# Half-chunk signals, half splits and a moved transpose in the expert loop of a two-layer decoder

## The edit

TensorE signals each half chunk (`mhalf_used`, two counts a chunk). ScalarE copies each chunk in two halves, each behind its own count. At a job's end the transposes of the last block and of the next rows come between the two halves of the down projection of block 5, where they stood behind both; `GATHER_AFTER` goes from chunk 39 to chunk 38. The split of a job's third chunk moves from the end of the job before (for the first job, from ahead of the loop) to the head of its own job, so that no split is made behind the last job. ScalarE's table load is made once ahead of the loop.

```diff
@@ -203,7 +203,7 @@
         slot_full = [ctx.enter_context(nc.semaphore(f"slot_full{s}")) for s in range(RING)]
         chunk_used = ctx.enter_context(nc.semaphore("chunk_used"))
         mslot_full = [ctx.enter_context(nc.semaphore(f"expert_slot_full{s}")) for s in range(MRING)]
-        mchunk_used = ctx.enter_context(nc.semaphore("expert_chunk_used"))
+        mhalf_used = ctx.enter_context(nc.semaphore("expert_half_chunk_used"))
         groups = {}
 
 
@@ -325,7 +325,7 @@
         gate_after = {last_chunk(fb, "w3"): fb for fb in range(NFB)}
         turn_after = {last_chunk(fb + 1, "w1"): fb for fb in range(NFB - 1)}
         FIRST_DOWN = last_chunk(0, "w2") - 1
-        GATHER_AFTER = NC - 3
+        GATHER_AFTER = last_chunk(NFB - 2, "w2") - 1
 
         N_PARAM = 9
         ZERO_FROM = 6
@@ -808,7 +808,8 @@
                         k, w = 4 * half + i, slice(512 * i, 512 * i + 512)
                         ins = three(b[:, :], h_hi[:, k, :], h_lo[:, k, :], w_hi[:, c % SPLITS, w],
                                     w_lo[:, c % SPLITS, w], k == 0, k == KD - 1)
-                    ins.then_inc(mchunk_used, 1)
+                        if i % 2:
+                            ins.then_inc(mhalf_used, 1)
 
             def turn(j, fb):
                 pe.wait_ge(ev("g_ready"), 7 * j + fb + 1)
@@ -816,9 +817,9 @@
                     ins = nc.tensor.transpose(bank[4][:, P * i:P * i + P], g_e[:, fb % 2, P * i:P * i + P], ident)
                 ins.then_inc(ev("turned"), 1)
 
-            def down(j, fb):
+            def down(j, fb, halves=(0, 1)):
                 pe.wait_ge(ev("turn_split"), 7 * j + fb + 1)
-                for half in range(2):
+                for half in halves:
                     c = 2 * order.index((fb, "w2")) + half
                     pe.wait_ge(ev("split_lo"), NC * j + c + 1)
                     for i in range(2):
@@ -849,10 +850,12 @@
                     if fb:
                         turn(j, fb - 1)
                     up(j, fb, "w3")
-                    if fb:
+                    if 0 < fb < NFB - 1:
                         down(j, fb - 1)
+                down(j, NFB - 2, (0,))
                 turn(j, NFB - 1)
                 turn_rows(j)
+                down(j, NFB - 2, (1,))
                 down(j, NFB - 1)
             pe.wait_ge(ev("selg_ready"), 1)
             for t in range(RT):
@@ -1107,7 +1110,7 @@
                 step(g.tensor_scalar(y_rows[i], y_rows[i], gates[c][:, t:t + 1], None, ALU.mult))
                 step(g.tensor_tensor(racc[:, t, :], racc[:, t, :], y_rows[i], ALU.add))
             pool.sem_inc(ev("combined"), 1)
-            for c in range(SPLITS):
+            for c in range(SPLITS - 1):
                 pool.wait_ge(mslot_full[c], 16 * (NC // MRING) * n_jobs)
                 pool.sem_inc(mslot_full[c], 16)
 
@@ -1382,10 +1385,13 @@
                                      ).then_inc(ev("token_squares"), 1)
                 token_rstd(t, 1, "token_squares", "token_rstd_first")
 
-            def split_hi(j, m):
-
-                act.wait_ge(mslot_full[m % MRING], 16 * ((NC // MRING) * j + m // MRING + 1))
-                copy(w_hi[:, m % SPLITS, :], mslot(m)).then_inc(ev("split_hi"), 1)
+            def split_hi(j, m, halves=(0, 1)):
+
+                if 0 in halves:
+                    act.wait_ge(mslot_full[m % MRING], 16 * ((NC // MRING) * j + m // MRING + 1))
+                for half in halves:
+                    w = slice(half * HALF // 2, (half + 1) * HALF // 2)
+                    copy(w_hi[:, m % SPLITS, w], mslot(m)[:, w]).then_inc(ev("split_hi"), 1)
 
             tokens_out(0, 0)
             split_hi(0, 0)
@@ -1399,7 +1405,6 @@
             tokens_out(1, 1)
             tokens_turned(1, 1)
             token_norm(1)
-            split_hi(0, 2)
             act.wait_ge(ev("margin"), 1)
             nc.scalar.activation(sm(104, 2), sm(106, 2), ACT.Exp).then_inc(ev("margin_exp"), 1)
 
@@ -1416,20 +1421,25 @@
             gather_hi()
             act.wait_ge(ev("jobs_ready"), 1)
             n_jobs = act.value_load(ints[0:1, 3:4], min_val=NE, max_val=MAX_JOBS)
+            nc.scalar.preload_act_table_set("silu_and_others")
             with act.Fori(0, n_jobs) as j:
-                nc.scalar.preload_act_table_set("silu_and_others")
+                split_hi(j, SPLITS - 1)
                 for c in range(NC):
-                    act.wait_ge(mchunk_used, NC * j + c + 1)
+                    if c < NC - 1:
+                        act.wait_ge(mhalf_used, 2 * NC * j + 2 * c + 1)
+                        split_hi(j, c + SPLITS, (0,))
+                    act.wait_ge(mhalf_used, 2 * NC * j + 2 * c + 2)
                     if c == GATHER_AFTER:
                         turn_hi(j, NFB - 1)
-                    if c == NC - 1:
+                    if c < NC - 1:
+                        split_hi(j, c + SPLITS, (1,))
+                    else:
                         act.wait_ge(ev("y_buffer_free"), j + 1)
                         copy(ysb[:, 0:512], bank[6][:, :]).then_inc(ev("y_evac"), 1)
                     if c in silu_after:
                         fb = silu_after[c]
                         nc.scalar.activation(e1[:, fb % 2, :], bank[2 * (fb % 2)][:, :], ACT.Silu
                                              ).then_inc(ev("silu_done"), 1)
-                    split_hi(j, c + SPLITS)
                     if c in turn_after:
                         turn_hi(j, turn_after[c])
                     if c == GATHER_AFTER:
@@ -1815,7 +1825,7 @@
                                        ).then_inc(ev("htok"), 1)
 
             def split_lo(j, m):
-                dve.wait_ge(ev("split_hi"), NC * j + m + 1)
+                dve.wait_ge(ev("split_hi"), 2 * NC * j + 2 * m + 2)
                 v.tensor_tensor(w_lo[:, m % SPLITS, :], mslot(m), w_hi[:, m % SPLITS, :].bitcast(F32), ALU.subtract
                                 ).then_inc(ev("split_lo"), 1)
 
@@ -1907,7 +1917,6 @@
             v.tensor_copy(ints[:, 0:4], row[:, 0:4]).then_inc(ev("jobs_ready"), 1)
             dve.wait_ge(ev("jobs_ready"), 1)
 
-            split_lo(0, 2)
             dve.wait_ge(ev("margin_exp"), 1)
             step(v.tensor_scalar(den, sm(104, 2), 1.0, None, ALU.add))
             step(v.reciprocal(g1, den))
@@ -1916,21 +1925,23 @@
 
             n_jobs = dve.value_load(ints[0:1, 3:4], min_val=NE, max_val=MAX_JOBS)
             with dve.Fori(0, n_jobs) as j:
+                split_lo(j, SPLITS - 1)
                 for c in range(NC):
                     if c == GATHER_AFTER:
                         turn_lo(j, NFB - 1)
                     if c == NC - 1:
-                        dve.wait_ge(mchunk_used, NC * j + NC)
+                        dve.wait_ge(mhalf_used, 2 * NC * j + 2 * NC)
                         dve.wait_ge(ev("y_buffer_free"), j + 1)
                         v.tensor_copy(ysb[:, 512:D], bank[7][:, :]).then_inc(ev("y_evac"), 1)
                     if c in gate_after:
 
                         fb = gate_after[c]
                         dve.wait_ge(ev("silu_done"), 7 * j + fb + 1)
-                        dve.wait_ge(mchunk_used, NC * j + c + 1)
+                        dve.wait_ge(mhalf_used, 2 * NC * j + 2 * c + 2)
                         v.tensor_tensor(g_e[:, fb % 2, :], e1[:, fb % 2, :], bank[2 * (fb % 2) + 1][:, :], ALU.mult
                                         ).then_inc(ev("g_ready"), 1)
-                    split_lo(j, c + SPLITS)
+                    if c < NC - 1:
+                        split_lo(j, c + SPLITS)
                     if c in turn_after:
                         turn_lo(j, turn_after[c])
                     if c == GATHER_AFTER:
```

## The program it belongs to

```
def _swiglu(h, w1, w3, w2):
    return (jax.nn.silu(h @ w1) * (h @ w3)) @ w2
...
    for e in range(N_EXPERTS):
        y = y + gate[..., e:e + 1] * _swiglu(h, w1[e], w3[e], w2[e]).astype(f32)
```

## Where the time went without the edit

| | |
|---|---|
| median of 3 runs | 1626.12 us (1625.7 to 1626.61) |
| the profiled execution | 1623.99 us |
| its span | 1622.5 us |
| TensorE (PE) busy | 1550.4 us, 96% |
| VectorE (DVE) busy | 1235.8 us, 76% |
| ScalarE (ACT) busy | 925.8 us, 57% |
| GpSimd (POOL) busy | 224.3 us, 14% |
| mean granted TensorE clock | 0.977 of full speed |
| traffic with HBM over the span | 272 GB/s |

### Its profile

How to read it: one execution, slowest core, us unless ns; L and a number is a source line. 1 busy time by engine, 2 the same in 40 slices (tenths; PEclk the granted TensorE clock), 3 DMA queues, 4 the chain that set the end, 5 groups by cost and what they waited for, 6 DMA issues and landing times.

```text
span 1622.5 us, 21050 instructions
## 1 busy us (share of the span) xinstructions
PE 1550.4 (96%) x7530; PEld 1248.2 (77%) x7530; DVE 1235.8 (76%) x1298; ACT 925.8 (57%) x898; POOL 224.3 (14%) x241
## 2 busy tenths in 40 slices
PE   7999989999899998999999999999999999999896
PEld 5646779999865756888887887887887887887684
DVE  5877448544467624888888888888888888888987
ACT  1315334334211434777777777777777777777675
POOL 4454000300044303500000000000000000002800
PEclk9999899999999988999999999999999999999998
DMA  8301247853630107999999999999999999999990
GB/s 279 140 0 53 58 142 251 308 166 122 225 118 22 52 27 264 397 377 369 393 375 358 394 375 353 395 378 360 394 375 360 391 378 357 393 377 353 378 376 29
DMA packets 210570, 442.56 MB, mean 273 GB/s; under 512 B 13571, under 2 KB 40777, under 8 KB 210521
## 3 DMA queue, kind: packets, MB, share of 16 engines
q1 hardware_dynamic: 203832, 427.42, 72.5%
q0 software_dynamic: 3168, 11.54, 1.8%
q10 hardware_dynamic: 3520, 2.95, 0.7%
HBM read 426.15 MB, written 15.73 MB: 272 GB/s over the span
## 4 chain that ended last, share of the span: by engine, by line
PE 89%; DVE 5%; ACT 3%; issue 2%; POOL 1%; DMA 0%; DVEq 0%; ACTq 0%; POOLq 0%
PE bank L400 87%; DVE weights_lo L1819 2%; PE bank L816 1%; ACT weights_hi L1134 1%; DVE expert_gT_lo L1888 0%; PE bank L563 0%; DMA late_region<-in_x 0%; ACT late_region L1134 0%; PE bank L747 0%; DVE rstd L1469 0%; DVE rstd L1466 0%; DVE rstd L1465 0%; ACT rstd_first L1138 0%; DVE small L1648 0%; ACT rstd_first L1139 0%
## 5 line engine op out<-in xcount | busy, mean ns | idle before, releaser
L1819 DVE TENSOR_TENSOR weights_lo<-weight_ring,weights_hi 128x2048 fp32r<-128x2048 f32 x339 | 785.2, 2320 | 142.6 <-ACT weights_hi L1134 142.4
L1134 ACT ACTIVATE weights_hi<-weight_ring 128x2048 fp32r<-128x2048 f32 x339 | 650.2, 1918 | 192.0 <-PE bank L400 191.9
L400 PE MATMUL bank<-weights_hi,expert_hT_hi 128*128 128x512 f32 x896 | 354.9, 396 | 4.3 <-DVE weights_lo L1819 2.1
L400 PE MATMUL bank<-weights_hi,expert_hT_lo 128*128 128x512 f32 x896 | 349.9, 391 | 0.0
L400 PE MATMUL bank<-weights_lo,expert_hT_hi 128*128 128x512 f32 x896 | 349.3, 390 | 0.0
L400 PEld LDWEIGHTS bank<-weights_hi,expert_hT_hi 128*128 128x128 f32 x896 | 168.3, 188 | 41.3 <-DVE weights_lo L1819 6.1
L400 PEld LDWEIGHTS bank<-weights_hi,expert_hT_lo 128*128 128x128 f32 x896 | 168.3, 188 | 35.8
L400 PEld LDWEIGHTS bank<-weights_lo,expert_hT_hi 128*128 128x128 f32 x896 | 168.6, 188 | 33.5
L400 PE MATMUL bank<-weights_hi,expert_gT_hi 128*128 128x512 f32 x448 | 175.7, 392 | 10.2 <-DVE expert_gT_lo L1888 9.4
L400 PE MATMUL bank<-weights_hi,expert_gT_lo 128*128 128x512 f32 x448 | 174.6, 390 | 0.0
L400 PE MATMUL bank<-weights_lo,expert_gT_hi 128*128 128x512 f32 x448 | 174.5, 389 | 0.0
(11 more groups left out here) (325 smaller groups left out, 1749.2 us busy)
## 6 DMA issues: line engine op xcount, KB each, us to landing
weight_ring<-in_moe_w SPq DMA_DIRECT2D x336, 1024.0 KB, 6.6
weight_ring<-in_dense_w SPq DMA_DIRECT2D x32, 1024.0 KB, 6.1
weight_ring<-in_w_in SPq DMA_DIRECT2D x8, 2048.0 KB, 12.7
weight_ring<-in_w_out SPq DMA_DIRECT2D x4, 2048.0 KB, 8.0
h_slots<-attn_temps SPq DMA_DIRECT2D x12, 512.0 KB, 8.2
attn_temps<-h_slots POOLq DMA_DIRECT2D x7, 512.0 KB, 6.3
y_slots<-hT POOLq DMA_DIRECT2D x7, 512.0 KB, 5.6
y_slots<-attn_temps SPq DMA_DIRECT2D x5, 512.0 KB, 8.0
```

The source lines that it names most:

```text
L400: return nc.tensor.matmul(o, lhsT, rhs, start=start, stop=stop)
L1134: return nc.scalar.activation(dst, src, ACT.Copy)
L1819: v.tensor_tensor(w_lo[:, m % SPLITS, :], mslot(m), w_hi[:, m % SPLITS, :].bitcast(F32), ALU.subtract).then_inc(ev("split_lo"), 1)
```

## On the chip

The edit saved 1.0% of the run time.

The changed kernel takes 1609.26 us in the median (1609.02 to 1611.6, four runs) against 1626.36 us before (1625.7 to 1627.11, four runs). The ratio is 0.9898 with a 95% interval of 0.9881 to 0.9915: faster by about 17 us. The profiled execution took 1609.02 us, its span is 1607.5 us, and the mean granted TensorE clock is 0.975. ScalarE is busy for 974.5 us instead of 925.8, VectorE for 1236.8 instead of 1235.8, TensorE for 1547.2 instead of 1550.4.

What follows compares the result with a forecast made beforehand. TensorE was taken to bound the expert loop, with one break per job. Job ends giving 8 to 11 us, about 1 in the last job, less 0 to 1 for the third split, made some 10 us: 1616 us, range 1610 to 1621.

Steps and rivals of the forecast that it cites:

- the stall as forecast: At each job's end TensorE idles 0.98 us; moved transposes remove it, 1.0 to 1.4 us per job, 8 to 11 in eight.
- the gate, needed 2.73 us earlier: At a job's end the gate must be ready 2.73 us earlier; it ended at 985.85, before 986.38.
- The slower 96 matmuls behind the stall: Behind the job-end break 96 matmuls take 22.35 us instead of 21.83; the 0.5 us more was put down to the restart.
- The table load: nothing.: ScalarE's table load in the loop stands beside work TensorE doesn't wait for, so moving it out gains nothing.
- The third split, "0 to 1 us lost": Moved to a job's start, the third split is needed about when it ends: 0 to 1 us lost in all.
- "Half splits bring nothing" but about 1 us in the last job: VectorE starts some 0.9 us sooner, worthless where TensorE doesn't wait; under GpSimd's combine in the last job, about 1 us saved.
- The rival: At each job's start chunk 2's split and extra ScalarE instructions make TensorE wait 2 us: 8 us slower, 1634 us; slower 0.04.

## Afterwards

### Why the prediction was wrong: the stall as forecast, the end and the table load missed

The forecast was 1616 us, 1610 to 1621, with a sum of some 10 us; measured were 1609.26 us, 17 us less than before and just below the range. A job's first transposes of a gated block are the mark below: a period is the time from this mark in one job to the mark in the next.

- **The main cause.** TensorE waited 0.98 us at every job's end for the split of the last transposed block. The moved transposes put a chunk of matmuls over that wait. With that part alone the kernel took 1614.77 us against 1625.76, the period fell from 120.01 to 118.78 us, and from the first mark on 10.1 us were gained, out of 15.96 for the whole change. The forecast said 8 to 11 us for it, and that the gate, needed 2.73 us earlier, would be there in time. Both are what the traces show: in the changed kernel the gate ended at 982.89 and the transposes that need it began at 984.31. This step was right, and so was its size.
- **The slower 96 matmuls behind the stall.** The forecast put their 0.5 us down to the restart alone. Part of it was something else: with only the table load taken out, the idle of 0.98 us stayed and the 96 matmuls took 22.05 instead of 22.35 us.
- **"The table load: nothing."** This step failed. The 1.28 us load stood ahead of the split of the job's fourth chunk, and TensorE's matmuls there came 0.36 and 0.34 us apart instead of 0.227. With only the load moved out, the period fell by 0.27 us, 1.9 us in seven. The Trainium skill, "ScalarE: Activation LUTs", section "What ACT_TABLE_LOAD costs", gives 1283 ns for the load, and the trace agrees with 1.28 us; it adds a drain of 1380 ns at every switch to a different set. The loop loads the same set in every turn, and the trace shows no drain there: ScalarE's next copy starts 0.01 us behind the load.
- **The end of the kernel, for which the forecast had no term.** This is what missed most. The stretch behind the last job's transposes of block 5 got 4.43 us shorter, from 38.41 to 33.98 us. About 1.25 us of that is the stall of the last job's end. The other 3.2 us are 1.56 us less waiting before the scatter (2.69 to 1.13) and 1.59 us less in its eight matmuls (5.29 to 3.70), at a granted clock of 1.00 instead of 0.69. The forecast priced the third split at the job's start and the half splits in the last job, and not what either does behind it. Before, a third split without a user stood there between the last down projection and the scatter.
- **Which part gives the end.** With only the third split moved, the wait before the scatter was 1.99 us and the eight matmuls still took 5.39 us. With only the half signals and half splits, the wait was 1.84 us and they took 3.69 us. In the changed kernel with the third split put back, the end was 0.71 us longer, and with both half copies waiting for the whole chunk 0.90 us longer; the eight matmuls stayed at 3.70 us in both. So both parts share the earlier start. What holds the clock up is not shown; these are single traces.
- **The third split, "0 to 1 us lost".** In the loop of the changed kernel its place costs nothing and gains nothing: put back, the period stays at 118.50 us. From the first mark on the trace with it put back was even 0.66 us shorter, 0.71 us longer at the end and 1.36 us shorter in the last job, for a reason that stays open.
- **"Half splits bring nothing" but about 1 us in the last job.** In the loop of the changed kernel that is so: with both half copies waiting for the whole chunk the period is 118.50 us too. Under GpSimd's combine in the last job their early start brings 0.94 us, as forecast, and 0.90 us at the end, which was missed. Alone, on the kernel before, they bring 8.3 us from the first mark on, since they shorten the same stall (0.98 to 0.62 us) and the same 96 matmuls (22.35 to 22.05 us) that the other parts shorten too. So the parts can't be added up from their runs alone.
- **The rival.** The forecast named as the strongest way to the other side that TensorE would wait 2 us at every job's start for the third chunk's split; that did not come. It came at 0.9 us a job where the third split was moved with the table load still in the loop: 1630.82 us. The forecast costed the two moves one by one, while in that kernel's chain the load stands ahead of the split that TensorE waits for.

The sum as it should have been: 10.6 us in seven periods (1.51 each, of which 1.24 by the transposes and 0.27 at the fourth chunk), 0.96 in the last job, 4.43 at the end, 16 in all, beside a difference of medians of 17.1. The rest is within what the unchanged stretch ahead of the loop varies by, 4 us over eight traces.

### What to carry to other kernels

When a loop of jobs is software-pipelined, read three places and not one: the end of a job, its first chunks, and what the loop leaves behind its last turn. Work that prepares a next job is wasted behind the last one and may stand on the way to the end. Look at the starts of neighbouring matmuls, and not only at the one long idle time: a gap of 0.13 us before one matmul and 0.11 before the next, once a job, came to 1.9 us in seven jobs.

### What the runs showed of the hardware

- The scatter's clock. The rows of the kernel before, stretch by stretch (us, busy times of PE, PEld, DVE, ACT and POOL, then granted clock, DMA share, GB/s):

```profile
1605.00:1606.40 1.40, 0.00 (x0) 0.00 (x1) 1.01 (x3) 1.38 (x3) 0.00 (x0) 0.94 0.00 0
1606.40:1607.20 0.80, 0.80 (x1) 0.50 (x2) 0.80 (x1) 0.80 (x1) 0.00 (x0) 0.50 0.00 0
...
1608.00:1609.00 1.00, 1.00 (x2) 0.34 (x1) 0.74 (x2) 0.00 (x0) 0.00 (x0) 0.50 0.00 0
...
1610.50:1611.70 1.20, 1.20 (x3) 0.19 (x1) 0.90 (x2) 0.00 (x0) 0.00 (x0) 1.00 0.00 0
```

  The eight matmuls as a whole, in the kernel before, in the changed kernel, and with only the third split moved:

```profile
1606.40:1611.70 5.30, 5.29 (x8) 2.08 (x8) 3.99 (x4) 1.17 (x1) 0.00 (x0) 0.69 0.00 0
```

```profile
1593.04:1596.75 3.71, 3.69 (x8) 1.43 (x8) 2.06 (x3) 0.93 (x1) 0.00 (x0) 1.00 0.00 0
```

```profile
1613.47:1618.90 5.43, 5.39 (x8) 2.00 (x8) 2.06 (x3) 0.07 (x1) 0.00 (x0) 0.69 0.00 0
```

  A granted clock of 0.50 is the lower level, 1.2 GHz, and 1.00 is 2.4 GHz. Behind an idle of 2.69 us the clock was at 0.50 when the scatter of the kernel before began, and rose within it. Idle times of 1.13, 1.84 and 2.08 us left it at 1.00 (3.70 us for the eight matmuls). In the kernel with only the third split moved, behind an idle of 1.99 us, it was still 1.00 for the first 0.8 us of the scatter, fell within it, and was 0.50 from 1615.00 to 1617.50. So the clock can fall when TensorE is at work again, and the length of the idle alone doesn't decide it between 1.99 and 2.08 us. TensorE had idled 0.98 us at the job's end before in the kernel with 1.99, and not at all there in the one with 2.08; whether that decides was not tried.

- VectorE under GpSimd's combine. The timelines of VectorE and GpSimd in the kernel after:

```profile
1493.95 12.44 DVE L1829 TENSOR_TENSOR weights_lo<-weight_ring,weights_hi 128x2048 fp32r<-128x2048 f32 x4 [0.35 <-ACT weights_hi L1137]
...
1492.20 4.13 POOL L1110 TENSOR_SCALAR late_region<-late_region,small 128x1024 f32<-128x1024 f32 x1 [6.52 <-DMA cosT<-y_slots,ints]
...
1499.10 6.88 POOL L1110 TENSOR_SCALAR late_region<-late_region,small 128x1024 f32<-128x1024 f32 x1
```

  Four subtractions take 12.44 us where one takes 2.29 elsewhere, and GpSimd's multiply takes 6.88 us there and 4.13 at 1492.20. The Trainium skill, "SBUF — State Buffer", section "Who interferes with whom", says that a VectorE instruction with two inputs in SBUF, as this subtraction has, contends with a GpSimd instruction that reads SBUF. The longer instructions on both sides agree with waiting inside them, though no run here took GpSimd's work away. The last job is 90.29 us with both half copies waiting for the whole chunk and 89.35 in the changed kernel, while five undisturbed blocks take 84.0 (654.64 to 738.64): 6.3 us lost with whole waits and 5.3 with half waits. The 5.3 us are still in the changed kernel.

- Splitting ScalarE's copy in two costs little: 1.06 us for 1024 columns against 1.92 for 2048. With the half signals and half splits alone ScalarE was busy for 60.6 us more over the kernel (986.4 against 925.8), and no piece of ScalarE stands in the chain of the changed kernel between 900 and 1060 us.
